# One-hot rows of an expert slot table: one broadcast comparison per tile and kind on VectorE, the token's number scaled in on ScalarE

**Profile.** The page is one execution under the profiler, slowest core; times in us unless marked ns, Lnnn a source line. Parts: engine busy times, 40 slices in busy tenths (PEclk is TensorE's granted clock), DMA queues, the critical chain, the costliest instruction groups (busy, mean ns, idle before and its releaser), DMA issues.

```text
span 1918.4 us, 32691 instructions
## 1 busy us (share of the span) xinstructions
PE 1818.3 (95%) x8372; PEld 1473.2 (77%) x8373; DVE 1330.8 (69%) x1552; ACT 861.6 (45%) x1044; POOL 858.6 (45%) x683
## 2 busy tenths in 40 slices
PE   5999999998899998799999999999999999999897
PEld 2788888886788766587888788887887777887786
DVE  6199999924856228968677877767676867677564
ACT  4110101023601123146666766765666756666565
POOL 3456767753556566144344433434443433434000
PEclk8999999998999999899999999999999999999999
DMA  3541111221233213389888999999989989886542
GB/s 114 181 132 54 44 55 66 101 102 61 104 132 123 91 55 116 149 286 353 225 282 250 326 294 312 289 275 326 276 252 309 308 257 305 282 262 210 185 139 81
DMA packets 114246, 372.29 MB, mean 194 GB/s; under 512 B 23968, under 2 KB 33312, under 8 KB 106016
## 3 DMA queue, kind: packets, MB, share of 16 engines
q1 hardware_dynamic: 83296, 293.88, 42.7%
q0 software_dynamic: 28608, 69.55, 16.1%
q10 hardware_dynamic: 2304, 8.39, 1.1%
HBM read 327.65 MB, written 82.10 MB: 214 GB/s over the span
## 4 chain that ended last, share of the span: by engine, by line
PE 76%; DVE 7%; DMA 5%; issue 4%; ACT 3%; POOL 2%; ACTq 1%; DVEq 0%; POOLq 0%; SPq 0%
PE bank L119 10%; PE bank L121 10%; PE bank L120 10%; PE bank L1056 7%; PE bank L1057 7%; PE bank L1061 7%; PE bank L1080 4%; PE bank L1081 4%; PE bank L1086 4%; PE bank L1045 4%; DMA xg<-h_rows,cur 2%; DMA dn_raw<-in_w_dn 2%; PE bank L1177 2%; PE bank L1179 2%; PE bank L1178 2%
## 5 line engine op out<-in xcount | busy, mean ns | idle before, releaser
L119 PE MATMUL bank<-x_hi,w_hi 128*128 128x512 f32 x832 | 331.9, 399 | 21.9 <-DVE x_lo L185 14.1
L789 POOL DMA_INDIRECT acc_rows<-y,cur x98 | 182.4, 1862 | 329.4 <-ACT y L1354 305.4
L121 PE MATMUL bank<-x_hi,w_lo 128*128 128x512 f32 x832 | 327.4, 394 | 0.0
L120 PE MATMUL bank<-x_lo,w_hi 128*128 128x512 f32 x832 | 327.4, 394 | 0.0
L1722 DVE TENSOR_TENSOR gu_lo<-gu_raw,gu_hi 128x1024 fp32r<-128x1024 f32 x260 | 306.9, 1221 | 24.2 <-ACT gu_hi L1358 23.5
L1056 PE MATMUL bank<-gu_hi,xh 128*128 128x512 f32 x776 | 311.9, 402 | 0.0
L1057 PE MATMUL bank<-gu_lo,xh 128*128 128x512 f32 x776 | 304.1, 392 | 0.0
L1061 PE MATMUL bank<-gu_hi,xl 128*128 128x512 f32 x776 | 281.6, 397 | 0.0
L1493 DVE SCALAR_TENSOR_TENSOR bank<-a_buf,c_w_dw,bank 128x1024 f32<-128x1024 f32 x232 | 276.8, 1283 | 0.0
L1358 ACT CAST gu_hi<-gu_raw 128x1024 fp32r<-128x1024 f32 x260 | 260.0, 1053 | 0.0
L119 PEld LDWEIGHTS bank<-x_hi,w_hi 128*128 128x128 f32 x832 | 158.6, 191 | 60.1 <-issue 20.2
(11 more groups left out here) (279 smaller groups left out, 2986.0 us busy)
## 6 DMA issues: line engine op xcount, KB each, us to landing
gu_raw<-in_w_gu SPq DMA_DIRECT2D x256, 512.0 KB, 5.7
dn_raw<-in_w_dn SPq DMA_DIRECT2D x64, 1024.0 KB, 8.3
w_raw<-in_w_mix SPq DMA_DIRECT2D x60, 512.0 KB, 3.4
acc_rows<-zeros SPq DMA_DIRECT2D x18, 512.0 KB, 5.6
acc_t<-acc_rows SPq DMA_DIRECT2D x16, 512.0 KB, 6.0
res<-in_x SPq DMA_DIRECT2D x8, 512.0 KB, 7.0
ga_d<-stage ACTq DMA_DIRECT2D x8, 512.0 KB, 2.6
gb_d<-stage ACTq DMA_DIRECT2D x8, 512.0 KB, 2.6
```

Of the source, the lines that this page charges most:

```text
L119: nc.tensor.matmul(o, wh[:, cols], x_hi[:, k, t], start=(i == 0), stop=False)
L120: nc.tensor.matmul(o, wh[:, cols], x_lo[:, k, t], start=False, stop=False)
L121: last = nc.tensor.matmul(o, wl[:, cols], x_hi[:, k, t], start=False, stop=(i == len(ks) - 1))
L789: nc.gpsimd.indirect_dma_start(acc_d[a], bass.IndirectOffsetOnAxis(ap=cur[3 + q][:], axis=0), y[q][:], None, bounds_check=S - 1, oob_is_er ...
```

**Timings so far.**

| what | value |
|---|---|
| median of 3 runs | 1928.47 us (1928.22 to 1928.49) |
| the profiled execution | 1920.07 us, span 1918.4 us |
| busy share of the span | PE 95%, PEld 77%, DVE 69%, ACT 45%, POOL 45% |
| stretch 760 to 790 us | PE 21.64 of 30 us busy, DVE 29.83, ACT 3.70, POOL 11.73; granted TensorE clock 0.89 |
| stretch 790 to 830 us | PE 34.37 of 40 us busy, DVE 31.31, ACT 5.85, POOL 13.64; granted TensorE clock 0.87 |
| first one-hot matrix starts, last list starts, shared_down goes on behind it | 762.68, 803.77, 805.74 us |

**Computes.**

```python
def moe_ffn(h, ...):
    ...
    _, top_idx = lax.top_k(masked, TOP_K)                # 8 experts per token, 1024 tokens
    ...
    order = jnp.argsort(flat_e)
    se, stok, sg = flat_e[order], flat_tok[order], flat_g[order]
    ...
    rank = jnp.arange(t * TOP_K, dtype=jnp.int32) - starts[se]
    dest = pstarts[se] + rank                             # slot of each (token, choice)
    tok_buf = jnp.zeros((total,), jnp.int32).at[dest].set(stok)
    ...
    routed, _ = lax.scan(expert_block, ...)               # blocks of 128 slots, gathered by tok_buf
    shared = (jax.nn.silu(xt @ w_s_gate) * (xt @ w_s_up)) @ w_s_down
    return (routed + shared).reshape(bsz, s, d)
```

**Modification.** For each tile, DVE writes all eight lane matrices with one comparison of 128 x 1024 elements whose two operands are broadcast views, and all eight block matrices with a second one; before, it was 16 instructions of 128 x 128. The multiplication by the token's number, which was the second operation of the lane instructions, becomes one ScalarE instruction per tile, in place. Other parts: four semaphores of PE's steps become one that counts; the DVE work `shared_gate(1)` moves from behind tile 1 to behind tile 2, and `shared_product(1)` from behind tile 6 to behind tile 7; PE's `list_tokens` waits for ScalarE's scaling.

```diff
     lane_id = [m.at(f"lane_id{q}", FREE + (8 + 4 * q) * KB, [P, TOP_K, P], F32R) for q in range(2)]
+    lane_oh = [m.at(f"lane_oh{q}", FREE + (8 + 4 * q) * KB, [P, TOP_K, P], F32) for q in range(2)]
     block_oh = [m.at(f"block_oh{q}", FREE + (16 + 8 * q) * KB, [P, TOP_K, P], F32R) for q in range(2)]
...
-        lg_made, lg_out, lg_back, scored, rt = sem("lg_made"), sem("lg_out"), sem("lg_back"), sem("scored"), sem("rt")
+        router_step, lg_out, scored, rt = sem("router_step"), sem("lg_out"), sem("scored"), sem("rt")
+        LOGITS, LOGITS_BACK, INVERSE_MADE, RANKED = 1, 2, 3, 4
         inverted, lg_scaled, diagonal = sem("inverted"), sem("lg_scaled"), sem("diagonal")
-        inv_made, inv_kept, h2_made, prep = sem("inv_made"), sem("inv_kept"), sem("h2_made"), sem("prep")
+        inv_kept, h2_made, prep = sem("inv_kept"), sem("h2_made"), sem("prep")
         rows_flipped, evacuated, row_out = sem("rows_flipped"), sem("evacuated"), [sem("row_out0"), sem("row_out1")]
-        ranked, chosen, gates_made, gates_out = sem("ranked"), sem("chosen"), sem("gates_made"), sem("gates_out")
+        lanes_scaled, chosen, gates_made, gates_out = sem("lanes_scaled"), sem("chosen"), sem("gates_made"), sem("gates_out")
...
             def list_tokens(n):
                 pe.wait_ge(blocked, n + 1)
-                pe.wait_ge(numbered, n + 1)
+                pe.wait_ge(lanes_scaled, n + 1)
                 for k in range(TOP_K):
                     last = nc.tensor.matmul(slots[3][:, 0:P], lane_id[n % 2][:, k, :], block_oh[n % 2][:, k, :],
                                             start=(n == 0 and k == 0), stop=(n == NT - 1 and k == TOP_K - 1))
...
             act.wait_ge(wp_in, 16 * (G + 2))
             nc.scalar.copy(sdn_hi[:], sdn_raw[:]).then_inc(sdn_rounded, 1)
             shared_round(0)
+
+            def scale_lanes(n):
+                act.wait_ge(numbered, n + 1)
+                nc.scalar.mul(lane_id[n % 2][:], lane_oh[n % 2][:], token[:, n:n + 1]).then_inc(lanes_scaled, 1)
+
+            for n in range(3):
+                scale_lanes(n)
             shared_sigmoid(1)
+            for n in range(3, NT):
+                scale_lanes(n)
             shared_round(1)
...
-            dve.wait_ge(ranked, 1)
+            dve.wait_ge(router_step, RANKED)
...
                     dve.wait_ge(row_out[0], 16 * (NT // 2))
                     dve.wait_ge(row_out[1], 16 * (NT // 2))
-                for k in range(TOP_K):
-                    at_k = slice(n * TOP_K + k, n * TOP_K + k + 1)
-                    last = v.tensor_scalar(lane_id[n % 2][:, k, :], ramp[:, 1:P + 1], lane_of[:, at_k], token[:, n:n + 1],
-                                           ALU.is_equal, ALU.mult)
-                last.then_inc(numbered, 1)
-                for k in range(TOP_K):
-                    at_k = slice(n * TOP_K + k, n * TOP_K + k + 1)
-                    last = v.tensor_scalar(block_oh[n % 2][:, k, :], ramp[:, 0:P], block_of[:, at_k], None, ALU.is_equal)
-                last.then_inc(blocked, 1)
-                if n == 1:
+                mine = slice(n * TOP_K, (n + 1) * TOP_K)
+                over_columns = lambda a: a[:, mine].unsqueeze(2).to_broadcast([P, TOP_K, P])
+                v.tensor_tensor(lane_oh[n % 2][:], ramp[:, 1:P + 1].unsqueeze(1).to_broadcast([P, TOP_K, P]), over_columns(lane_of),
+                                ALU.is_equal).then_inc(numbered, 1)
+                v.tensor_tensor(block_oh[n % 2][:], ramp[:, 0:P].unsqueeze(1).to_broadcast([P, TOP_K, P]), over_columns(block_of),
+                                ALU.is_equal).then_inc(blocked, 1)
+                if n == 2:
                     shared_gate(1)
-                if n == 6:
-                    shared_product(1)
+            shared_product(1)
             dve.wait_ge(sh_rounded, 2)
             v.tensor_tensor(sh_lo[:, 1], us[:, 1], sh_hi[:, 1], ALU.subtract).then_inc(sh_split[1], 1)
```

More of the change, by code:

```diff
@@ L943, in logits_back @@
                     last = nc.tensor.transpose(slots[3][:, t * P:t * P + E + 1], lg[0:E + 1, t * P:(t + 1) * P], ident[0:E + 1, 0:E + 1])
-                last.then_inc(lg_back, 1)
+                last.then_inc(router_step, 1)
             def inverse_to_all():
@@ L950, in inverse_to_all @@
                     last = nc.tensor.matmul(slots[3][:, t], ones[:], dg.rearrange("p t e -> p (t e)")[:, t], start=True, stop=True)
-                last.then_inc(inv_made, 1)
+                last.then_inc(router_step, 1)
             def token_rows(n):
@@ L968, in ranks @@
                 nc.tensor.matmul(slots[3][:, 0:TE], upper[:], masked[:], start=True, stop=True)
-                nc.tensor.matmul(slots[3][:, TE:2 * TE], ones[:], masked[:], start=True, stop=True).then_inc(ranked, 1)
+                nc.tensor.matmul(slots[3][:, TE:2 * TE], ones[:], masked[:], start=True, stop=True).then_inc(router_step, 1)
             def list_tokens(n):
                 pe.wait_ge(blocked, n + 1)
-                pe.wait_ge(numbered, n + 1)
+                pe.wait_ge(lanes_scaled, n + 1)
                 for k in range(TOP_K):
@@ L1029, in _ @@
             pe.wait_ge(squared, 2 * KC)
-            sum_of_squares(part_sq, True).then_inc(lg_made, 1)
+            sum_of_squares(part_sq, True).then_inc(router_step, 1)
             chunk(END, x_hi, x_lo, in_first_up)
@@ L1299, in _ @@
                 nc.scalar.mul(x_hi[:, k, :], res1[:, k, :], g_ffn[:, k:k + 1]).then_inc(h_rounded2, 1)
-            act.wait_ge(lg_made, 1)
+            act.wait_ge(router_step, LOGITS)
             nc.scalar.copy(lg[0:E + 1, :], slots[2][0:E + 1, :]).then_inc(lg_out, 1)
-            act.wait_ge(lg_back, 1)
+            act.wait_ge(router_step, LOGITS_BACK)
             nc.scalar.activation(rt8[:], lg3[:, :, E], ACT.Sqrt, bias=eps[:], scale=1.0 / D).then_inc(rooted, 1)
@@ L1305, in _ @@
             nc.scalar.activation(score[:], masked[:], ACT.Sigmoid).then_inc(scored, 1)
-            act.wait_ge(inv_made, 1)
+            act.wait_ge(router_step, INVERSE_MADE)
             nc.scalar.copy(inv2[:], slots[3]).then_inc(inv_kept, 1)
```

**Predicted.** VectorE's one-hot tiles were taken to bound the kernel's end. Tiles and stalls save 19.4 us, less rounding (1.05), split (1.2) and waits (some 2), net about 15 us: 1913 us, between 1908 and 1920.

**Outcome.** The edit hardly moved the run time (-0.37%).

The kernel after takes 1919.74 us (1918.51 to 1923.27) against 1928.35 us before (the median of the six runs of this comparison): a ratio of 0.9963, 95% interval 0.9949 to 0.9976, so 7 us by the ratio and 8.6 us by the medians. The direction was forecast, the size was not: the forecast was 15 us.

A forecast was written before the change was run, and what follows sets the result against it.

The forecast's parts named there:

- What bounds the kernel there: End of the kernel, 762.68 to about 805 us: VectorE's one-hot tiles set the pace, so a shorter stretch moves all that follows forward.
- The cost of a tile: VectorE's one-hot tiles: 2.4 us each from two broadcast comparisons, against about 3.7 us, saving 1.2 us x 8 = 9.7 us.
- The holds: Two lane groups 5.4 and 4.3 us too long beside GpSimd: another 9.7 us saved if the new form avoids these stalls.
- rounding and split behind the last tile: Second shared product, now behind tile 7: its rounding (1.05 us on ScalarE) and split (1.2 us) come on the path.
- VectorE's waits for TensorE: In the one-hot stretch VectorE will wait here and there for TensorE's lists, some 2 us as an estimate.
- The ScalarE hop: Scaling on a mostly idle ScalarE adds one hop per tile, hidden by the block comparison beside it.
- The strongest rival: Broadcast comparison slow beside GpSimd: 6 us a tile, eight tiles add about 9 us net, 1938 us; chance of slower 0.03.
- The clock: TensorE, with fewer pauses, should keep its clock (0.89 and 0.87 granted there); counted inside the sum, no size of its own.

**Why the prediction was right in direction and too large in size.**

**The main cause.** The kernel became faster (1928.35 to 1919.74 us, ratio 0.9963) because VectorE, on which the end of the kernel hangs while it makes the one-hot matrices, needs 2.27 us a tile in place of 3.62 us, 10.8 us over eight tiles. The stage in which it does so, from the first lane comparison to the second half of the shared down projection, fell from 42.9 to 33.7 us. It did not fall further because comparisons stand still while a TENSOR_TENSOR of GpSimd runs: four of the sixteen take 3.4 to 4.6 us, 9.9 us too long in sum. With one operand of each comparison put into PSUM, and all else as after the change, they take at most 1.225 us, the stage takes 26.3 us, and the kernel 1909.09 us, ratio 0.9912 to the kernel before.

**What bounds the kernel there.** The prediction said that the lists set the end in this stretch and that what follows moves with them. That was right: a stage shorter by 9.2 us gave 8.6 us between the medians (4.6 to 9.8 us by the interval of the ratio), and one shorter by 16.5 us (operand in PSUM) gave 16.5 us (1925.63 to 1909.09, beside other runs of before).

**The cost of a tile.** Forecast 2.4 us a tile and 9.7 us saved, from a broadcast TENSOR_TENSOR of 1.215 us; measured 2.27 us and 10.8 us. The cost was right; the saving was booked a little low, as the forecast's own figures (2.13 + 1.64 less 2 x 1.215 us) give 1.34 us a tile and 10.7 us, and not 1.2 and 9.7. With sixteen small comparisons a tile and the rest of the change made, a tile took 3.14 us and the stage 39.5 us, so the merging makes most of the gain (5.8 of 9.2 us), and the multiplication moved to ScalarE, with the order, the rest.

**The holds: the step that failed.** The prediction saw that two lane groups took 9.7 us too long beside GpSimd, put it down to the short TENSOR_SCALAR form, and booked the 9.7 us in full as a gain "if the new form avoids them", with nothing to show that it would. It does not. Taking the GpSimd work in the stage away from the kernel before (its two multiplications cut to one column, its two subtractions replaced by copies on ScalarE) shortened the stage by 9.7 us (42.9 to 33.2), so that was their price before; after the change the excess is 9.9 us. So this term of the sum, forecast as a gain of 9.7 us, was a loss of 0.2 us. With the same work taken away from the kernel after, no comparison was longer than 1.227 us, the stage took 26.8 us and the kernel 1910.42 us. The trace of the kernel before could have told, in two lines from other stretches (ns min/median/max, first and last start):

```profile
L1535 DVE TENSOR_TENSOR x_lo<-conv,x_hi x8: 1209/1217/3419, 517.0 to 527.2; 128x1024 fp32r<-128x1024 f32 x8
...
L1493 DVE SCALAR_TENSOR_TENSOR bank<-a_buf,c_w_dw,bank x232: 1276/1284/1289, 91.9 to 382.4; 128x1024 f32<-128x1024 f32 x116
```

The first is a TENSOR_TENSOR of the size of the new comparisons with both operands in SBUF: one of its eight took 3.419 us, beside a GpSimd instruction that ended 1.08 us before it. The second reads one operand from PSUM, and none of its 232 was longer than 1.289 us, with GpSimd busy for 200 of the 292 us in which they ran, three quarters of it with TENSOR_TENSORs. So the short form was not the condition: a TENSOR_TENSOR with both operands in SBUF was held before the change as well, and one form with an operand in PSUM never was.

The section "Who interferes with whom" of the page "SBUF — State Buffer" of the Trainium skill states that a VectorE instruction with two SBUF inputs contends with a GpSimd instruction that reads SBUF. The same section calls the ports that the two engines share an exclusive lock, and says that issue order decides which of them is blocked. For the TENSOR_TENSORs of GpSimd the traces agree: each of the four long comparisons ends about 1.1 us after one of these ends, and with one input in PSUM none is longer than 1.225 us. For GpSimd's TENSOR_SCALAR, which has one tensor input in SBUF, the trace of the kernel before shows otherwise, and the measurement decides (timeline, POOL and DVE):

```profile
714.48 2.84 POOL L737 TENSOR_SCALAR h<-res,c_g_ffn 128x1024 f32<-128x1024 f32 x1
716.71 1.22 DVE L1572 TENSOR_TENSOR dg<-ident,r_inv 128x1024 f32<-128x1024 f32 x1
...
723.60 2.84 POOL L737 TENSOR_SCALAR h<-res,c_g_ffn 128x1024 f32<-128x1024 f32 x1
725.56 0.69 DVE L1592 TENSOR_TENSOR flags<-r_gsc 128x512 f32<-128x512 f32 x1
...
726.42 3.27 POOL L737 TENSOR_SCALAR h<-res,c_g_ffn 128x1024 f32<-128x1024 f32 x1
727.01 1.49 DVE L1594 TENSOR_TENSOR flags<-r_gsc 128x512 f32<-128x512 f32 x1
```

The first DVE line is the 1.215 us from which the tile was forecast. It ran beside GpSimd and was not held: it ended 0.61 us after the GpSimd instruction, where the held comparisons end about 1.1 us after theirs. But that instruction was a TENSOR_SCALAR, and the four of the stage are TENSOR_TENSORs, so this row was no sign that the new form would be free there. Which property of the GpSimd instruction makes the difference was not tried.

**What stands against the gain.** The prediction charged 2.25 us for rounding and split behind the last tile and 2 us for VectorE's waits for TensorE. After the change, the tail behind the last tile and the product is 0.6 us longer (2.38 us against 1.82), and VectorE waited 0.75 us. The whole sum as measured: 10.8 from the tiles, 0.2 lost on the holds, 0.6 on the tail, 0.75 on the wait, 9.2 us. As forecast: 9.7 + 9.7 - 2.25 - 2, about 15 us. Without the holds VectorE does catch up with TensorE more often (3.1 us of waits in the kernel with the operand in PSUM, where 2 us had been estimated). In that kernel the stage is 16.5 us shorter than before, near the forecast 15 us; in part that is luck, as the tail was charged 1.7 us too much, the tiles were booked 1.1 us too low and the waits 1.1 us too low.

**The ScalarE hop.** It was taken as hidden behind the block comparison. Nearly: TensorE waited 1.7 us for the scaling in two places, off the chain that sets the stage, which ended with VectorE's split.

**The strongest rival.** The prediction's way to a slower kernel was a comparison that is slow beside GpSimd, at 1938 us. GpSimd did slow the comparisons, but at another price: a held one loses the rest of one GpSimd instruction (2.2 to 3.4 us), and only four were held, one for each of the four GpSimd instructions in the stage. The 1.489 us that the prediction priced it by is no measure of either: an undisturbed comparison of twice that size took 1.21 us, and the one of 1.489 us was not held to the end of the GpSimd instruction beside it (727.01 + 1.49 = 728.50, against 726.42 + 3.27 = 729.69). Why it took longer than the 0.69 us of one of its size and form stays open.

**The clock.** In 762 to 806 us the granted TensorE clock was 0.85 before, 0.88 after, and 0.96 with the operand in PSUM, where TensorE's waits for block matrices were gone. In these three it rose as the pauses fell, as forecast. But in the kernel before with GpSimd quiet it was 0.84, although these waits had fallen from 14.0 to 6.1 us, so their sum alone does not set it. It has no term of its own in the sum.

**What stays open.** The two profiled executions, before and after, differ by 1.6 us at their ends although the stage differs by 9.2 us. The stretch from the start of the first expert output's copy out of PSUM to the start of the last, and the rest of the kernel behind it took 942.1 and 135.3 us in the one of before, 944.4 and 139.7 us in the one of after; in the other four kernels it was 941.0 to 945.0 and 138.1 to 139.6 us. Since the kernel before with GpSimd quiet shows 945.0 and 138.1 us, I take the profiled execution of before to be a lucky one; this was not tested by a second trace of the unchanged kernel.

**What to carry to other kernels.**

When a VectorE instruction is longer than its twins, look at what GpSimd does until it ends: if the end follows the end of a GpSimd instruction, the time is a hold, and another instruction form with two operands in SBUF can inherit it, as here. Look also at what GpSimd executes: a row that ran undisturbed beside one kind of its instructions (1.215 us beside a TENSOR_SCALAR) says nothing of another kind (3.4 to 4.6 us beside TENSOR_TENSORs). Before a hold is booked as a gain, name what in the new form frees it; here a copy of 129 columns of one operand into PSUM (0.30 us) was worth 7.4 us of the stage. Merging sixteen small instructions into two saves their own time (3.14 to 2.27 us a tile here) and leaves such holds as they are.

**What the runs showed of the hardware.**

A held instruction shows no wait in the trace: it starts and is long (4.61 us in place of 1.21). The hold goes both ways. Where a comparison of 1024 elements per partition was already running, the GpSimd instruction grew too: its 1024-element products and split took 3.06 to 3.33 us after the change, against 2.40 to 2.42 us with the operand in PSUM. Beside the small instructions of 128 elements per partition they kept 2.35 to 2.52 us, so the larger VectorE instructions also cost GpSimd some 0.7 to 0.9 us each time. Not every GpSimd instruction holds VectorE: beside GpSimd's TENSOR_SCALAR of 128x1024 (2.84 us) a TENSOR_TENSOR of 128x1024 took 1.22 us and one of 128x512 took 0.69 us, with both operands in SBUF.
